# A selective-scan and convolution backbone with experts: the last part of both out-projections by token tile, with the first tile's norms, logits and shared product beside it

## The diff under test

In both mixers the last four chunks run for token tile 0 first, then for tile 1. A new `front` gives the mixer's block the norms of both tiles, the turn of both, and tile 0's scale and shift, shared product and logits. Tile 0's turn stands on TensorE ahead of tile 1's last chunk. The weights of the shared product, the router and expert 4 are loaded in the mixer's block; for that the expert block's buffers are laid out beside the mixer's. The expert block keeps tile 1's scale and shift, logits and shared product (matmuls 128 columns wide in place of 256, so twice as many in all). Its first gather now follows the whole shared product; the transposes and tables that yield `tab_ready` stand inside and behind the first group's gate and up product, not ahead of it. The load of the last norm's row moves to the end of the stream of weights. For the last group, the scatter of the group before stands ahead of the gate and up product.

```diff
+            fr.load(sp)
+            fr.load_more(sp)
 
...
+            def project_last(g, t):
+
+                pe.wait_ge(wout_landed[g % 4], 16 * (g // 4) + 16)
+                pe.wait_ge(yT_sb, g + 1)
+                for j in range(2):
+                    for h in range(2):
+                        mm = pe.matmul(pa[:, 2 * t + h, :], b.yT[:, 2 * g + j, P * t:P * (t + 1)], wout[g % 4][:, j, 512 * h:512 * (h + 1)],
+                                       start=False, stop=g + j == G, skip_group_check=True)
+                if g == G - 1:
+                    mm.then_inc(fr.out_done, 1)
 
...
-                project_out(g)
+            for t in range(TT):
+                for g in range(4, G):
+                    project_last(g, t)
+                    if t == 1 and g == G - 2:
+                        fr.turn(pe, 0)
+            fr.first_tile(pe)
+            fr.turn(pe, 1)
 
...
+def front(c, a, m, layer):
+
...
+    hreg = [c.hT[:, 4 * t:4 * t + 4, T:2 * T] for t in range(TT)]
+    as4 = lambda ap: ap.rearrange("p (k n) -> p k n", k=4)
+    y = lambda t: pa[:, 2 * t:2 * t + 2, :].rearrange("p b n -> p (b n)")
+    one = lambda n: m.nrm[:, n:n + 1]
+
+    def load(sp):
+        sp.dma_start(m.gux[:], a["sh_gate_up"][layer]).then_inc(m.sgw_landed, 16)
+        for part in range(2):
+            load_gate_up_half(sp, a, m, layer, 4, 4, part, m.gu_landed[4])
+
+    def load_more(sp):
+        sp.dma_start(m.rwf, a["router_w"][layer]).then_inc(m.w_landed, 16)
+        sp.dma_start(m.dny[:], a["sh_down"][layer]).then_inc(m.sgw_landed, 16)
+
+    def turn(pe, t):
+        pe.wait_ge(xn_ready, t + 1)
+        for k in range(KD):
+            mm = pe.transpose(pt[:, 2 * t + k // 4, P * (k % 4):P * (k % 4 + 1)], hreg[t][:, k // 2, P * (k % 2):P * (k % 2 + 1)], ident)
+            if k % 4 == 3:
+                mm.then_inc(ht_ps, 1)
+
+    def first_tile(pe):
+        pe.wait_ge(ht_act, 4)
+        pe.wait_ge(ht_dve, 4)
+        pe.wait_ge(m.sgw_landed, 32)
+        shared_in(pe, c, m, 0, 0, 32)
+        pe.wait_ge(m.w_landed, 16)
+        logits(pe, c, m, 0)
+
+    def square(act):
+        ch = Chain(act, r_act)
+        for t in range(TT):
+            act.wait_ge(out_done, t + 1)
+            signal(act, act.activation(m.bc[:, 2, :], y(t), ACT.Square, accum_out=one(t)), y_sq, t + 1)
+            act.wait_ge(y_ms, t + 1)
+            signal(act, act.activation(one(4 + t), one(2 + t), ACT.Sqrt), y_rt, t + 1)
+            act.wait_ge(x_new, t + 1)
+            signal(act, act.activation(m.bc[:, 2, :], c.x[:, t, :], ACT.Square, accum_out=one(8 + t)), x_sq, t + 1)
+            act.wait_ge(x_ms, t + 1)
+            signal(act, act.activation(one(12 + t), one(10 + t), ACT.Sqrt), x_rt, t + 1)
+            if t == 0:
+                act.wait_ge(ht_ps, 1)
+                for k in range(4):
+                    signal(act, turned_left(act, c, m, 0, k), ht_act, k + 1)
+        ch.link(act.activation(m.wsl[:], c.cst[:, C_ONE:C_ONE + 1], ACT.Sigmoid))
+
+    def update(dve):
+        ch = Chain(dve, r_dve)
+        for out, src in ((m.idb, C_ID), (m.tub, C_TU), (m.oneb, C_ONE)):
+            ch.post(dve.tensor_copy(out[:], c.cst[:, src:src + P]))
+        ch.post(dve.tensor_copy(m.pixb[:], c.cst[:, C_PIX:C_PIX + 1]))
+        ch.post(dve.memset(m.negb[:], -1.0))
+        ch.link(dve.memset(m.st[:].bitcast(F32), 0.0))
+        dve.wait_ge(m.bc_landed, 16)
+        for t in range(TT):
+            dve.wait_ge(y_sq, t + 1)
+            signal(dve, dve.tensor_scalar(one(2 + t), one(t), 1.0 / D, EPS, ALU.mult, ALU.add), y_ms, t + 1)
+            dve.wait_ge(y_rt, t + 1)
+            ch.link(dve.reciprocal(one(6 + t), one(4 + t)))
+            ch.link(dve.scalar_tensor_tensor(out=hreg[t], in0=as4(y(t)), scalar=one(6 + t), in1=as4(m.bc[:, 0, :]), op0=ALU.mult, op1=ALU.mult))
+            signal(dve, dve.tensor_tensor(as4(c.x[:, t, :]), as4(c.x[:, t, :]), hreg[t], ALU.add), x_new, t + 1)
+            dve.wait_ge(x_sq, t + 1)
+            signal(dve, dve.tensor_scalar(one(10 + t), one(8 + t), 1.0 / D, EPS, ALU.mult, ALU.add), x_ms, t + 1)
+            dve.wait_ge(x_rt, t + 1)
+            ch.link(dve.reciprocal(one(14 + t), one(12 + t)))
+            signal(dve, dve.tensor_scalar(hreg[t], as4(c.x[:, t, :]), one(14 + t), None, ALU.mult), xn_ready, t + 1)
+            if t == 0:
+                dve.wait_ge(ht_ps, 2)
+                for k in range(4):
+                    signal(dve, turned_right(dve, c, m, 0, k + 4), ht_dve, k + 1)
+
+    f = Bag()
+    f.out_done, f.load, f.load_more, f.turn, f.first_tile, f.square, f.update = out_done, load, load_more, turn, first_tile, square, update
+    return f
...
+def shared_in(pe, c, m, t, lo, hi):
+
+    for i in range(lo, hi):
+        k, j = i // 4, i % 4
+        mm = pe.matmul(c.pt[:, t, P * j:P * (j + 1)], m.sgw[:, k, P * j:P * (j + 1)], c.hT[:, k, P * t:P * (t + 1)], start=i == 0, stop=k == KD - 1, skip_group_check=True)
+    return mm
...
-            sp.dma_start(m.rwf, a["router_w"][layer]).then_inc(w_landed, 16)
-            sp.dma_start(m.gux[:], a["sh_gate_up"][layer]).then_inc(sgw_landed, 16)
-            sp.dma_start(m.dny[:], a["sh_down"][layer]).then_inc(sgw_landed, 16)
             for n in range(4):
                 load_down(sp, a, m, layer, n, n, m.dn_landed[n])
             for part in range(2):
-                load_gate_up_half(sp, a, m, layer, 4, 4, part, m.gu_landed[4])
-            for part in range(2):
-                sp.wait_ge(sgu_ps, 2) if part else sp.wait_ge(sgu_half, 1)
+                sp.wait_ge(sgu_ps, part + 1)
                 load_gate_up_half(sp, a, m, layer, 5, 5, part, m.gu_landed[5])
             load_down(sp, a, m, layer, 5, 5, m.dn_landed[5])
             sp.wait_ge(tab_ready, 1)
...
-                    sp.dma_start(m.bc[:, 0, :], bc_row(a, (3, 9)[layer])).then_inc(m.bc_landed, 16)
...
+            sp.dma_start(m.bc[:, 0, :], bc_row(a, (3, 9)[layer])).then_inc(m.bc_landed, 16)
...
-            for t in range(TT):
-                pe.wait_ge(xn_ready, t + 1)
-                for n in (0, 2, 1, 3):
-                    for k in (2 * n, 2 * n + 1):
-                        mm = pe.transpose(pt[:, n, T * (k % 2) + P * t:T * (k % 2) + P * (t + 1)], hreg[t][:, k // 2, P * (k % 2):P * (k % 2 + 1)], ident)
-                    if t == TT - 1:
-                        mm.then_inc(ht_ps, 1)
-            pe.wait_ge(w_landed, 16)
             for k in range(4):
-                pe.wait_ge(ht_act, k + 1)
-                pe.wait_ge(ht_dve, k + 1)
-                for side in range(2):
-                    mm = pe.matmul(pa[64 * side:64 * (side + 1), 0, 0:T], m.rw[:, k + 4 * side, :], c.hT[:, k + 4 * side, 0:T], start=k == 0, stop=k == 3)
+                pe.wait_ge(h2_act, k + 1)
+                pe.wait_ge(h2_dve, k + 1)
+                mm = logits(pe, c, m, 1, (k,))
             mm.then_inc(lg_half, 1)
...
-            shared_in(2, 11)
+            shared_in(pe, c, m, 1, 4, 16).then_inc(sgu_ps, 1)
+            shared_in(pe, c, m, 1, 16, 20)
 
             pe.wait_ge(chosen, 1)
...
             mm.then_inc(cum_ps, 1)
-            shared_in(11, 16)
+            shared_in(pe, c, m, 1, 20, 32).then_inc(sgu_ps, 1)
...
+            pe.wait_ge(sact_ready, 1)
             pe.wait_ge(h_lo, TT)
             gather(0)
-            shared_in(16, 19)
             turn(0)
-            shared_in(19, 27)
-            turn_parts()
-            shared_in(27, 32)
-            tables()
-            pe.wait_ge(sgu_act, 1)
             for g, tile in enumerate(plan):
                 n = tile.n
                 own = range(before[g], before[g] + n)
+                if g == last:
+                    scatter(g - 1, banks).then_inc(scat, 1)
+                    slots(g, tile)
                 pe.wait_ge(xt_act, g + 1)
                 pe.wait_ge(xt_dve, g + 1)
                 for k in range(KD):
...
                                        start=k == 0, stop=k == KD - 1)
                     if k % 4 == 3:
                         mm.then_inc(gu_ps, 1)
+                    if g == 0 and k == 5:
+                        turn_parts()
+                if g == 0:
+                    tables()
                 if g == 2:
                     shared_out()
-                if g > 0:
-                    scatter(g - 1, banks[:3])
-
...
                 if g < last:
+                    if g > 0:
+                        scatter(g - 1, banks[:3])
+                    slots(g, tile)
                     gather(g + 1)
...
-                if g > 0:
+                if 0 < g < last:
                     scatter(g - 1, banks[3:]).then_inc(scat, 1)
...
+            sp.wait_ge(conv_ps, KD - DIRECT)
+            sp.wait_ge(direct_ready, DIRECT)
+            fr.load(sp)
+            sp.wait_ge(sw, KD)
+            sp.wait_ge(fr.out_done, 1)
+            fr.load_more(sp)
...
-            for k in range(KD):
+            def project_out(k, t):
+
                 pe.wait_ge(sw, k + 1)
```

(146 more changed lines are left out.)

32 lines of the change are left out of this document (12 added, 20 removed).

## The computation

```python
for i in range(DEPTH):
    ...
    yl = mamba_mixer(...) if is_ssm else conformer_mixer(...)   # both end in  y @ w_out
    x = x + g1 * rms_norm(yl, norm_mix_post[i])
    hl = rms_norm(x, norm_ffn_pre[i]) * (1 + sc2) + sh2
    x = x + g2 * rms_norm(moe_ffn(hl, ...), norm_ffn_post[i])

def moe_ffn(h, ...):
    scores = jax.nn.sigmoid(h @ router_w)          # logits, then top 8 of 64 experts in 4 of 8 groups
    ...
    routed = sum over chosen experts of gate * ((silu(h @ w_gate[e]) * (h @ w_up[e])) @ w_down[e])
    shared = (silu(h @ s_gate) * (h @ s_up)) @ s_down
    return routed + shared
```

## Where the time went without the edit

| | |
|---|---|
| time, median of 3 | 1608.02 us (1607.64 to 1610.63) |
| the profiled execution: its time, its span | 1610.92 us, 1608.4 us |
| mean granted TensorE clock | 0.967 of full speed |
| PE, DVE, ACT busy | 1470.6, 659.5, 407.7 us |
| moved by DMA | 529.97 MB, mean 330 GB/s |

### Its profile

One profiled execution on the slowest core, in us unless ns is written; L12 is line 12 of the kernel. 1 busy time (PEld: TensorE's weight loads), 2 busy tenths in 40 slices (PEclk: granted clock), 3 DMA queues, 4 the chain that ended last, 5 costly groups with the idle time before them and its releaser, 6 DMA issues. The chain is left out here.

```text
span 1608.4 us, 20957 instructions
## 1 busy us (share of the span) xinstructions
PE 1470.6 (91%) x7898; PEld 766.0 (48%) x7898; DVE 659.5 (41%) x1336; ACT 407.7 (25%) x715; POOL 3.7 (0%) x6
## 2 busy tenths in 40 slices
PE   4999999999979999999989857997999999998964
PEld 2655656566545444444434316744544444443431
DVE  2577777778335222222222216935422222222222
ACT  3333333334131121212212112033212212121211
POOL 0000000000000000000000000000000000000000
PEclk9999999999989999999999978998999999999997
DMA  9675576536546999999999967365899999999994
GB/s 379 272 274 225 221 275 256 219 124 238 197 194 273 394 423 420 422 421 421 420 421 420 421 265 320 98 234 242 312 391 421 421 420 421 421 422 421 420 421 202
DMA packets 76639, 529.97 MB, mean 330 GB/s; under 512 B 8869, under 2 KB 12389, under 8 KB 17530
## 3 DMA queue, kind: packets, MB, share of 16 engines
q1 hardware_dynamic: 76538, 528.62, 81.1%
HBM read 526.45 MB, written 2.14 MB: 329 GB/s over the span
## 5 line engine op out<-in xcount | busy, mean ns | idle before, releaser
L1198 PE MATMUL pt<-gu,bc 128*32 128x512 f32 (+1 forms) x1600 | 264.8, 611 | 45.9 <-DMA gu<-in_gate_up 28.6
L388 PE MATMUL pa<-hT,gu 128*128 128x512 f32 (+1 forms) x512 | 198.1, 543 | 1.9 <-ACT hT L601 1.9
L1450 DVE TENSOR_REDUCE wsl<-pt 64x1 f32<-64x3 f32 (+2 forms) x128 | 20.3, 158 | 437.9 <-PE pt L1212 435.5
L1198 PEld LDWEIGHTS pt<-gu,bc 128*32 128x32 f32 (+1 forms) x1600 | 80.7, 122 | 223.4 <-issue 223.2
L1198 PE MATMUL pt<-guy,bc 128*64 128x512 f32 (+1 forms) x384 | 148.5, 613 | 3.9 <-DMA gux<-in_gate_up 3.9
L1198 PE MATMUL pt<-gux,bc 128*64 128x512 f32 (+1 forms) x320 | 148.6, 618 | 0.0
L388 PEld LDWEIGHTS pa<-hT,gu 128*128 128x128 f32 x512 | 97.1, 191 | 91.0 <-issue 86.9
L1468 DVE TENSOR_TENSOR ys<-pt,ys 128x512 fp32r<-128x512 f32 x104 | 72.0, 692 | 159.0 <-ACT ys L1295 159.0
L1175 PE MATMUL pa<-ys,st 128*128 128x512 f32 x416 | 123.3, 419 | 2.9 <-DVE ys L1468 2.9
L1286 ACT ACTIVATE sg<-pt 128x256 f32<-128x256 f32 x52 | 20.0, 385 | 399.9 <-PE pt L1198 399.9
L1234 PE MATMUL pt<-dn,actT 128*64 128x512 f32 (+1 forms) x576 | 109.4, 597 | 2.6 <-DMA dn<-in_down 2.6
(11 more groups left out here) (346 smaller groups left out, 1757.2 us busy)
## 6 DMA issues: line engine op xcount, KB each, us to landing
gu<-in_gate_up SPq DMA_DIRECT2D x176, 1024.0 KB, 25.9
dn<-in_down SPq DMA_DIRECT2D x64, 1024.0 KB, 27.1
guy<-in_gate_up SPq DMA_DIRECT2D x40, 1024.0 KB, 26.1
gux<-in_gate_up SPq DMA_DIRECT2D x40, 1024.0 KB, 26.5
hT<-in_down SPq DMA_DIRECT2D x32, 1024.0 KB, 26.9
dn<-in_ada_rest SPq DMA_DIRECT2D x28, 1024.0 KB, 16.5
gu<-in_w_in SPq DMA_DIRECT2D x7, 3072.0 KB, 11.0
dnz<-in_down SPq DMA_DIRECT2D x16, 1024.0 KB, 26.6
```

What stands on the lines that cost most here:

```text
L388: mm = pe.matmul(out[:, 0:2 * T - t0], w[:, k, :], c.hT[:, k, t0:2 * T], start=k == 0, stop=k == KD - 1)
L1198: mm = pe.matmul(pt[rows, 0, :], XT[:, k, rows], m.gu[own[i] % GU_SLOTS][:, 512 * k:512 * (k + 1)], start=k == 0, stop=k == KD - 1)
L1450: dve.tensor_reduce(m.wsl[rows, :], pieces[rows, i, :], AX.X, ALU.add).then_inc(wsl_ready, 1)
```

## Forecast, written ahead of the run

It took the stream of weights, about 421 GB/s, as the bound; first weights' shift, slot waits and row's load gave about -3 us in layer 1 and -4.5 in layer 0, together -7.5: 1600.5 us, between 1595 and 1607.5.

## Timing with the edit

The edit cost 0.73% of the run time.

| | before | after |
|---|---|---|
| time, median | 1608.97 us (1607.64 to 1610.63) | 1620.82 us (1619.82 to 1621.35) |
| ratio | | 1.0073, 95% interval 1.006 to 1.0086 |
| profiled execution: its time, its span | 1610.92, 1608.4 us | 1621.32, 1619.5 us |
| granted clock, mean | 0.967 | 0.963 |
| PE busy | 1470.6 us | 1483.4 us |

The account below looks back on a forecast made before the run.

Parts of the forecast that it names:

- Only what the stream gains counts, not what TensorE gains: Both expert blocks: they end by their stream of weights, about 421 GB/s once full, so TensorE's own gains do not count.
- The first group starts 3 us earlier in layer 1, 6 us in layer 0: Expert block's start: the shared product leaves the stretch between gather and first group, so this group starts that much earlier.
- The table comes some 5 us later, and matters to the stream alone: Behind the first group's product: table some 5 us later than the issue at 1136.7 us that waits for it.
- the sum: Per layer, first dynamic weights, slot waits, row's load: layer 1 +1 - 2.7 - 1.2, layer 0 -1 - 2.5 - 1.2 us.
- TensorE waits 2 to 3 us ahead of tile 0's turn: Layer 1's out-projection: 6.9 us of shadow against 7.8 us of norms, turn four matmuls ahead of the end; wait 2 to 3 us.
- 14 us of shadow: Layer 0: TensorE work said to cover one tile's norms, 14 us, with logits about 2 us earlier.
- Logits about 1 us later in layer 1, 2 us earlier in layer 0: Ahead of the expert blocks: logits about 1 us later than before in layer 1, about 2 us earlier in layer 0.
- The row's load leaves the stream's path, 1.2 us in each layer: Stream of weights: the row's load, 0.5 MB, leaves its path, a gain of 1.2 us in each layer.
- The rival: Late table starves the stream by its full 5 us in each layer, nothing absorbs it: 1613 us; slower given 0.09.
- the waits for slots: Stream waiting for TensorE's slots, 2.0 us at 1192 to 1196, 1.8 at 556 to 560, about 0.7 more per layer: should go.

## Afterwards

### Why the prediction was wrong

**The main cause, in one sentence.** The expert block's start was put in an order in which its second group begins later, 4.0 us in layer 0 and 11.1 us by layer 1, and the span grew by those 11.1 us; with three orders in that start changed and the moved norms, logits and shared product left where the change put them, the kernel took 1601.02 us, faster than the 1608.97 us of the kernel before. In the changed kernel VectorE split the gather's rows only behind the shared product's activation, it copied the first group's turned rows only behind the table's chain, and TensorE did the table's work late in the first group and behind it. Moving the first of these alone gave back 4.8 us, moving the table's work alone 5.2 us; no run moved the copy alone, so the share of each in the 19.8 us of all three isn't known.

TensorE's rows give the shift by stretches, in us:

| | layer 0 before | layer 0 changed | layer 1 before | layer 1 changed |
|---|---|---|---|---|
| end of the logits, from the span's start | 477.9 | 474.7 | 1112.9 | 1118.4 |
| from there to the first gather | 11.9 | 16.9 | 12.0 | 15.9 |
| gather to first group | 11.3 | 7.8 | 11.3 | 7.8 |
| first group to second group | 14.5 | 20.3 | 14.5 | 19.7 |

What moving the shared product won between gather and group, 3.6 us, was lost ahead of the gather (5.0 and 4.0 us), and 5.8 and 5.3 us more were lost behind the first group's start. Of layer 1's later logits 3.65 us are the delay that layer 0 handed on.

**"Only what the stream gains counts, not what TensorE gains": wrong, and the step on which the rest hung.** The prediction saw that the stream of weights stood half idle for want of free buffers (slots) at 556 to 560 and 1192 to 1196 us, and took 2.5 and 2.7 us off for such waits. But a gap there means that at this point TensorE, which frees the slots, is the later one, so what delays TensorE ahead of it counts one for one. Over eight kernels the time from the second group's start in layer 1 to the end was 456.6 to 458.1 us, while that start moved from 1142.4 to 1164.2 us. The gap did not close in the changed kernel. Windows of the changed kernel (us, busy time of five engines, granted clock as a share of 2.4 GHz, DMA share, GB/s):

```profile
560.00:570.00 10.00, 9.94 (x75) 4.61 (x68) 2.26 (x8) 1.69 (x4) 0.00 (x0) 1.00 0.77 286
570.00:580.00 10.00, 10.00 (x67) 3.61 (x68) 2.50 (x4) 2.00 (x4) 0.00 (x0) 1.00 1.01 425
```

The stream idled 2.3 us in the first of these windows, and 1.8 us in 556 to 560 before the change; in layer 1 it idled 1.8 us at 1200 to 1208 us, and 2.0 us at 1192 to 1196 before.

**The first group starts 3 us earlier in layer 1, 6 us in layer 0: wrong.** It started 1.8 us earlier in layer 0 (501.08 to 499.27) and 2.2 us later in layer 1 (1136.24 to 1142.10, of which 3.65 us came from layer 0's delay). The prediction took the shared product, 7.2 us of TensorE's time in layer 0, out of the stretch between gather and group. It never followed VectorE, whose order is that of the program. There the split of the rows was put behind the shared activation, which first waits 2.63 us for ScalarE and with it for the whole shared product; so the work that left the stretch behind the gather stood ahead of it. And the copy that releases the group had always stood behind the chain for the table; before, it ended at 497.4 us, while TensorE had work until 501.1 us, and it cost nothing. With the rows put ahead of the activation, and nothing else, the kernel took 1616.07 us, and TensorE now waited 3.8 us ahead of the group. With sixteen matmuls of no use laid into TensorE's wait ahead of the gather it took 1621.13 us: gather and turn ran at full clock, and still the group began only when VectorE's copy was done. The Trainium skill, "Perfetto Trace Analysis", section "Tensor Engine Instruction (MATMUL, LD_WEIGHTS)", says that VectorE takes what is queued on it strictly in order; the traces agree, with the copy at 498.94 us in the kernel with those matmuls, though the turn it reads had ended by 495.9 us.

**The table comes some 5 us later, and matters to the stream alone: the delay was right in kind and too small, and its second reader was missed.** The issue that waits for the table came 9.1 us later in layer 0 and 16.2 us later in layer 1, 12.5 us of them layer 1's own. The stream's first chosen gate and up weights, which the sum had at -1 us in layer 0 and +1 us in layer 1, came 9.1 and 14.9 us later, 11.3 us of these layer 1's own. The table also yields the placement that the second group's gather reads. From the first group's start to the second's took 14.5 us before and 20.3 us after, in layer 0. The difference of 5.8 us is 1.3 us of transposes and table matmuls now in that stretch, 0.3 us of wait ahead of the table's matmuls, 1.9 us ahead of the gather (1.7 us of it counted as a wait for VectorE's placement, `sr`), and 2.3 us of low clock in the group: its first 24 matmul rows took 7.55 us to the next work, and at the 0.219 us each of the kernel before they take 5.26 us. With the table's transposes moved ahead of the group and its matmuls into the group's middle the kernel took 1615.65 us. What the low clock costs was isolated by no run of its own.

**"TensorE waits 2 to 3 us ahead of tile 0's turn": right, 2.39 us; its price was larger.** The wait is layer 1's. The last chunk behind it ran at half clock, 3.51 us for what takes 1.9 us without the wait. With layer 1's out-projection split by token tile from the third chunk on, not from the fifth, the kernel took 1616.94 us, 3.9 us less. With the turn behind the last chunk it took 1622.92 us, no gain: TensorE then waited 1.96 us for the copies of the turned tile. Layer 0 had no wait ahead of the turn: there the last four groups of two chunks, eight chunks of sixteen and not four as the description of the change has it, go by token tile, which is where the prediction's 14 us of shadow come from. Logits about 1 us later in layer 1, 2 us earlier in layer 0: 1.9 us later (1112.94 to 1118.44 us, less 3.65) and 3.2 us earlier (477.9 to 474.65 us); the direction was right.

**The row's load leaves the stream's path, 1.2 us in each layer: no gain seen.** The load had stood ahead of the gap, where the stream waits for TensorE anyway. The stretch from layer 1's second group to the end is 457.7 us with it and without it there. No run moved the load alone.

**The rival,** a late table that starves the stream by 5 us in each layer, named 1613 us. Twice 5 us on 1608 us is 1618 us; 1613 us comes out only if the waits for slots still go. The table was late, but the stream's start was not what set the time: with the table early again 5.2 of 11.9 us came back; in layer 0 the stream's first chosen gate and up weights were issued 4.2 us sooner (514.17 to 510.01 us), the second group began 2.5 us sooner, and the later wait for slots, and with it the stream, moved by 2.5 us (562.26 to 559.75 us), with TensorE and not with the table.

**The clock.** In the changed kernel, after TensorE stood still from 487.4 to 491.5 us, the granted clock was at half speed (1.2 GHz) through gather, turn and the first 4.7 us of the first group's product. Windows of the changed kernel:

```profile
488.00:490.00 2.00, 0.00 (x0) 0.00 (x0) 1.75 (x2) 0.08 (x1) 0.00 (x0) 1.00 0.83 180
490.00:492.00 2.00, 0.48 (x1) 0.50 (x2) 1.90 (x4) 0.00 (x0) 0.00 (x0) 0.60 0.95 397
...
502.00:504.00 2.00, 2.00 (x8) 0.66 (x6) 0.00 (x0) 0.00 (x0) 0.00 (x0) 0.50 0.00 0
504.00:506.00 2.00, 2.00 (x12) 0.66 (x10) 0.00 (x0) 0.00 (x0) 0.00 (x0) 0.99 0.00 0
```

At gather and turn the low clock was not on the path, as the sixteen added matmuls showed; its price in the group, 2.3 us by the sum above, is an estimate. The Trainium skill, "TensorE: Matmul & The Clock Gate", section "What's actually happening", has the low rate as the default, released by activity; the windows agree, 1.00 falling to 0.50 behind the standstill and back to 0.99 once the product ran without a break.

### What to carry to other kernels

In these kernels a stream that ran at 421 GB/s nearly throughout, and paused some 2 us for a free slot, wasn't the bound at that point: the time followed the engine that frees the slot, and no gain was seen from what was taken off the stream ahead of the pause. To check for this, measure the distance from the event that frees the slots to the end; if it is constant over variants, only what moves that event matters. And when work that covered an engine's wait is moved away, follow what the other engines still have ahead of the next handover, in their own order: here three changes of order turned 1.0073 of the time before into 0.9951.

### What the runs showed of the hardware that was not expected

- Halving the columns of a float32 matmul with 128x128 weights cost next to nothing per column at full clock: 64 rows of the shared product with 128 columns took 7.31 us (0.114 us each), where those with 256 columns took 2.43 us for 10 (0.243 us each). Doing it by token tile doubled the rows at half the time each.
- One standstill of 4.1 us was followed by 12 us of half clock (492 to 504 us), with waits of 0.7 and 1.3 us between the matmuls in it. A wait placed later, 3.84 us ahead of the first group, left the group just as slow (24 matmuls in 7.61 us).
- The same code in layer 0 began its second group at 519.58 us in one profiled execution (changed kernel) and at 517.53 us in another, of the kernel in which only layer 1's out-projection was split earlier. Most of that, 1.7 us, was there already when tile 1 was turned (469.48 and 467.78 us).
